# Running maxima sent through DRAM, decays through a small transpose, in a two-layer decoder step

## The edit

The four-row maxima `rM` are stored to a DRAM buffer and loaded back in two broadcast loads into the tile `EM`, on all 128 partitions; VectorE subtracts them from the mask there. The three bf16 parts, the constants and the four products fall away. The decays go through a transpose of four rows in place of a product, and VectorE adds the two halves. The mask has its own step behind the rotation (`rope`); TensorE waits for the reading of the small tokens (`tok_read`) where it waited for the mask. In a layer's last unit retention's weights are taken behind the second slice of output weights on VectorE. Some semaphores are merged.

```diff
+        def spread_maxima(sp, n):
+            sp.wait_ge(E["rows_scan"], keep(sp, n + 1))
+            sp.dma_start(maxima_d[:, :], rM).then_inc(E["m_spread"], 16)
+            sp.wait_ge(E["m_spread"], keep(sp, 48 * n + 16))
+            for o in range(2):
+                sp.dma_start(EM[:, 2 * o:2 * o + 2, :], maxima_d.rearrange("(i o) t -> o i t", o=2)[o].partition_broadcast(P)
+                             ).then_inc(E["m_spread"], 16)
...
             for p in range(NBLK):
                 keep_sample(p)
+                if p == (2 if layer else 3):
+                    spread_maxima(sp, N0)
...
             def unit(n, c, odd, attn, more):
                 if more:
+                    spread_maxima(sp, n)
                     next_x(n, c, "p_ready", n)
                     turn_probs(sp)
...
+                    spread_maxima(sp, n)
                     sp.wait_ge(E["p_ready"], n)
                     turn_probs(sp)
...
             def spread_rows(n):
                 pe.wait_ge(E["rows_ready"], n + 1)
-                for g in range(4):
-                    MM(T[1][:, g * P:(g + 1) * P], slot3[:, g, :], thirds[0:96, :], start=True, stop=True)
-                MM(T[0][:, P:P + 2], const4("parity"), dR, start=True, stop=True)
-                TR(T[0][:, 0:P], rowsP[:], ident).then_inc(E["tok_psum"], 1)
+                TR(T[0][:, 0:P], rowsP[:], ident)
+                TR(T[0][:, P:P + 4], decay_rows[:], ident[0:4, 0:4]).then_inc(E["tok_psum"], 1)
...
                 def due(k):
                     if k == KT - 1:
-                        pe.wait_ge(E["em_masked"], n + 1)
+                        pe.wait_ge(E["tok_read"], n + 1)
                         values_due(n)
...
-                pe.wait_ge(E["em_masked"], n + 1)
                 r_turn(n, T[1])
...
                 cp(cA, rA)
-                cp(thirds[32:36, :], second[:])
                 af(rE4, rA, ACT.Exp, bias=nML).then_inc(E["rows_exp"], 1)
...
                 rs_(V.tensor_tensor_scan(rM, rA, rA, mprev, ALU.max, ALU.max))
-                rs_(V.tensor_scalar(first_third, rM, -1.0, None, ALU.mult))
                 V.tensor_scalar(nML, rM[:, P - 1:P], -1.0, None, ALU.mult)
-                rs_(V.scalar_tensor_tensor(rest, rM, -1.0, first_third, ALU.mult, ALU.subtract))
-                V.tensor_tensor(rmt, rb, rM, ALU.add)
-                rs_(V.tensor_copy(second[:], rest))
-                rs_(V.tensor_tensor(last_third, rest, second[:], ALU.subtract))
-                V.memset(small_p[:, 114:115], 0.0).then_inc(E["rows_scan"], 1)
+                V.tensor_tensor(rmt, rb, rM, ALU.add).then_inc(E["rows_scan"], 1)
...
-                V.tensor_scalar(dR, const4("pair"), rE2[:, P - 1:P], None, ALU.mult).then_inc(E["rows_ready"], 1)
+                V.tensor_scalar(decay_rows[:], const4("parity"), rE2[:, P - 1:P], None, ALU.mult).then_inc(E["rows_ready"], 1)
...
-                V.tensor_copy(tok_p[:], T[0][:, 0:160].rearrange("p (q c) -> p q c", c=32)[:, :, 0:4])
-                V.tensor_tensor(EM, heads(T[1]), const("mask").unsqueeze(1).to_broadcast([P, 4, P]),
-                                ALU.add).then_inc(E["em_masked"], 1)
+                V.tensor_copy(tok_p[:], T[0][:, 0:160].rearrange("p (q c) -> p q c", c=32)[:, :, 0:4]
+                              ).then_inc(E["tok_read"], 1)
+
+            def m_mask(n):
+                dve.wait_ge(E["m_spread"], keep(dve, 48 * n + 48))
+                V.tensor_tensor(EM, const("mask").unsqueeze(1).to_broadcast([P, 4, P]), EM,
+                                ALU.subtract).then_inc(E["em_masked"], 1)
...
             def m_keys(n):
-                dve.wait_ge(E["em_masked"], n + 1)
+                dve.wait_ge(E["tok_read"], n + 1)
+                V.tensor_tensor(tdec, tdecays[:, 0::2], tdecays[:, 1::2], ALU.add)
...
                 tokens(n)
                 rope(n, NBLK * n + 4)
+                m_mask(n)
                 m_keys(n)
...
                 if not more:
-                    w_out_lo(dve, layer, range(0, 3))
+                    w_out_lo(dve, layer, range(0, 2))
+                    r_weights(n)
+                    w_out_lo(dve, layer, range(2, 3))
                     q_lo(n, NBLK * n + 7)
                     v_change_lo(n, odd)
-                    w_out_lo(dve, layer, range(3, 4))
-                    r_weights(n)
-                    w_out_lo(dve, layer, range(4, KT))
+                    w_out_lo(dve, layer, range(3, KT))
```

More of the change, by code:

```diff
@@ L85 @@
                      ("mask_s", 64), ("dmat_s", 256), ("inter_s", 4), ("tail_s", 4), ("full_s", 2),
-                     ("own", 8), ("own4", 4), ("one", 1), ("slot3", 256), ("past", 128), ("past_t", 32)])
+                     ("own", 8), ("own4", 4), ("one", 1), ("past", 128), ("past_t", 32)])
 C4, N4 = layout([("parity", 128), ("pair", 2), ("slot", 4), ("ones", 128), ("keep", 64), ("drop", 64),
@@ L128, in shape_constants @@
     put("one", np.ones(P))
[L129 to L133, removed]
     i = np.arange(P)
@@ L228, in build @@
         ps_d = nc.dram_tensor("ps_d", (TS, IN_COLS), F32, kind="Internal").ap()
+        maxima_d = nc.dram_tensor("maxima_d", (M_HEADS, CHUNK), F32, kind="Internal").ap()
         toep = nc.dram_tensor("toep", (A_HEADS, COPIES * TOEP), F32, kind="Internal")
@@ L279, in build @@
         rowsP = sb("rowsP", [P, P])
-        thirds = sb("thirds", [P, P], BF16)
-        second = sb("second", [4, P], BF16)
+        decay_rows = sb("decay_rows", [4, P])
         sm4 = sb("sm4", [4, 8])
@@ L369, in build @@
         ident_loaded, table_loaded = map(sem, ["ident_loaded", "table_loaded"])
-        toep_psum, toep_sb, toep_stored = map(sem, ["toep_psum", "toep_sb", "toep_stored"])
+        toep_made, toep_stored = map(sem, ["toep_made", "toep_stored"])
         def load_layer(eng, layer):
@@ L629, in build @@
                  "oT_psum", "oT_ready", "o_psum", "o_read", "mixa_ready", "proj_done", "proj_evac",
-                 "rows_psum", "rows_abs", "rows_ln", "rows_scan", "rows_exp", "rows_ready", "tok_psum", "em_masked",
+                 "rows_psum", "m_spread", "tok_read", "rows_abs", "rows_ln", "rows_scan", "rows_exp", "rows_ready", "tok_psum", "em_masked",
                  "em_ready", "mqk_psum", "mqk_ready", "mS_psum", "wM_ready", "m_inter_read", "kw_ready",
@@ L638, in build @@
         c_head = Chain("dve_head", 10, UNIT_STEPS)
-        c_rows = Chain("dve_rows", 9, UNIT_STEPS)
+        c_rows = Chain("dve_rows", 5, UNIT_STEPS)
         c_attn = Chain("dve_attn", 9, UNIT_STEPS)
@@ L675, in mix_count @@
             return 16 * (layer * MIX_TILES[mix_place(t)] + t // 3 + 1)
-        fgain_loaded = sem("fgain_loaded")
         c_tok = Chain("dve_tok", 2)
@@ L686, in build @@
         p_rows = mix_pair.rearrange("p (s h c) -> p s h c", s=2, h=A_HEADS)
-        tE2, tA, tE3, tE4, tdec = (tok_p[:, i, :] for i in range(5))
+        tE2, tA, tE3, tE4, tdecays = (tok_p[:, i, :] for i in range(5))
         sq = sc_xr2[:, 0:512]
@@ L700, in build @@
         rf, ri, rlf, rb = (EM[0:4, i, :] for i in range(4))
[L701 to L704, removed]
+        rab = rex
+        mprev, nML = sm4[:, 0:1], sm4[:, 1:2]
+        tdec = small_p[:, 120:122]
         def slot_banks(width):
@@ L762, in store_toeplitz @@
         def store_toeplitz(sp):
-            sp.wait_ge(toep_sb, 1)
+            sp.wait_ge(toep_made, 2)
             sp.dma_start(bass.AP(toep, 0, [[COPIES * TOEP, A_HEADS], [TOEP, COPIES], [1, TOEP]]),
@@ L877, in unit @@
                         sp.dma_start(final_g, A["final_norm_gain"].unsqueeze(0).partition_broadcast(P)
-                                     ).then_inc(fgain_loaded, 16)
+                                     ).then_inc(gain_loaded, 16)
                     for i, b in enumerate(("mqk", "mvo")):
@@ L922, in output_sp @@
             sp.wait_ge(E["h_ready"], NE)
+            sp.wait_ge(E["v_steps"], 4 * NE)
             load_mix(sp, layer, 1)
@@ L996, in start_pe @@
             pe.wait_ge(table_loaded, 32)
-            nc.tensor.matmul(B[0][0:A_HEADS, 0:TOEP], tab, oneh, start=True, stop=True).then_inc(toep_psum, 1)
+            nc.tensor.matmul(B[0][0:A_HEADS, 0:TOEP], tab, oneh, start=True, stop=True).then_inc(toep_made, 1)
         def prompt_transpose(pe, n):
@@ L1573, in prompt_act @@
                 block_sum(act, layer, 3)
-                act.wait_ge(toep_psum, 1)
-                cp(gt, B[0][0:A_HEADS, 0:TOEP]).then_inc(toep_sb, 1)
+                act.wait_ge(toep_made, 1)
+                cp(gt, B[0][0:A_HEADS, 0:TOEP]).then_inc(toep_made, 1)
                 block_hi(act, layer, 2)
@@ L1781, in start_dve @@
             V.memset(neg, MASKED)
-            V.memset(thirds[:], 0.0)
             V.memset(rowsP[:], 0.0).then_inc(E["cleared"], 1)
@@ L2400, in output_dve @@
             if last_layer:
-                dve.wait_ge(fgain_loaded, 16)
+                dve.wait_ge(gain_loaded, 16 * (DEPTH + 1))
             for at in range(2 * TILES):
```

## The program it belongs to

```python
b = jnp.cumsum(fc, axis=-1)                       # fc: log-sigmoid of the forget gate
d_log = jnp.where(causal, b[..., :, None] - b[..., None, :] + ic[..., None, :], -jnp.inf)
g = b + m[..., None]
m_t = jnp.maximum(g, jnp.max(d_log, axis=-1))     # running maximum, one per token and head
w_intra = jnp.exp(d_log - m_t[..., None]) * jnp.einsum('bhtd,bhsd->bhts', qc, kc)
...
decay = jnp.exp(b[..., -1] + m - m_new)           # one per head, scales the state
C_new = decay[..., None, None] * C + jnp.einsum('bhs,bhsd,bhse->bhde', w_s, kc, vc)
```

## The kernel as it stood

| what | value |
|---|---|
| median of 3 runs | 1962.51 us |
| the profiled execution | 1964.97 us, span 1963.2 us |
| granted TensorE clock, mean | 0.995 |
| TensorE busy | 1903.3 us, 97% |
| VectorE busy | 1666.1 us, 85% |
| ScalarE, GpSimd busy | 896.7 us, 303.7 us |
| chain that ended last | TensorE 68%, VectorE 19%, issue 6%, ScalarE 4%, DMA 2% |
| L1101, the four products, 32 chunks | 12.3 us busy |
| L1102, the product for the decays, 32 chunks | 12.1 us busy |
| TensorE's waits at L1154 (r_out) for L2141 (retention's weights) | 4.1 us, 3 times |
| TensorE's waits at L594 for L585 (low halves of input weights) | 5.2 us, 5 times |
| issue to landing, 300 to 346 us: x, 512 KB | 4.0 us |
| the same: a table half of the rotation, 32 KB | 2.0 us |
| the same: the turning of the probabilities | 5.5 us |
| VectorE's idle time, 300 to 346 us | 0.70 + 0.38 + 0.64 + 0.34 us, each behind ScalarE |

### Its profile

One profiled execution on the slowest core, in us unless ns is written; L12 is line 12 of the kernel. 1 busy time (PEld: TensorE's weight loads), 2 busy tenths in 40 slices (PEclk: granted clock), 3 DMA queues, 4 the chain that ended last, 5 costly groups with the idle time before them and its releaser, 6 DMA issues.

```text
span 1963.2 us, 38591 instructions
## 1 busy us (share of the span) xinstructions
PE 1903.3 (97%) x13950; PEld 1055.3 (54%) x13950; DVE 1666.1 (85%) x4128; ACT 896.7 (46%) x2374; POOL 303.7 (15%) x288
## 2 busy tenths in 40 slices
PE   6999999999999999999999999999999999999998
PEld 3555555555555555444455555555555555554443
DVE  7898999989998999665478989998998999988776
ACT  7844445544445446232166454445444444562100
POOL 3011111111111121020011111111111111111100
PEclk9999999999999999999999999999999999999999
DMA  9222222222222225897642223222222222358652
GB/s 338 59 45 52 63 51 51 51 51 64 59 51 51 51 54 146 173 251 187 188 153 63 52 57 68 51 51 51 51 57 59 55 61 51 92 148 193 158 151 97
DMA packets 303431, 184.17 MB, mean 94 GB/s; under 512 B 267847, under 2 KB 277000, under 8 KB 303180
## 3 DMA queue, kind: packets, MB, share of 16 engines
q1 hardware_dynamic: 287348, 151.36, 32.0%
q0 software_dynamic: 7424, 29.43, 4.4%
q10 hardware_dynamic: 8568, 2.18, 0.5%
HBM read 85.24 MB, written 41.06 MB: 64 GB/s over the span
## 4 chain that ended last, share of the span: by engine, by line
PE 68%; DVE 19%; issue 6%; ACT 4%; DMA 2%; POOL 1%; DVEq 0%; POOLq 0%; SPq 0%; ACTq 0%
PE J L594 43%; PE J L1362 12%; PE W L1024 2%; DMA ST<-ST 1%; PE W L1110 1%; PE J L1085 1%; ACT W L578 1%; PE W L1141 1%; DVE W L2012 1%; DMA W<-in_w_in 1%; DVE sc_xr L1933 1%; DVE W L585 1%; DVE W L1932 1%; PE W L1154 1%; PE T L1132 1%
## 5 line engine op out<-in xcount | busy, mean ns | idle before, releaser
L594 PE MATMUL J<-W,uT_mix 128*128 128x512 f16 (+2 forms) x3072 | 608.2, 355 | 6.1 <-DVE W L585 4.8
L594 PE MATMUL J<-W,x_mix 128*128 128x512 f16 (+2 forms) x3072 | 603.9, 353 | 4.2 <-issue 2.8
L594 PEld LDWEIGHTS J<-W,uT_mix 128*128 128x128 f16 x3072 | 296.0, 99 | 276.7 <-issue 11.0
L594 PEld LDWEIGHTS J<-W,x_mix 128*128 128x128 f16 x3072 | 295.7, 98 | 271.0 <-issue 6.9
L1481 ACT ACTIVATE PB<-J,out_scale 128x512 f32<-128x512 f32 (+2 forms) x224 | 132.4, 591 | 245.5 <-PE J L594 237.0
L1362 PE MATMUL J<-W,EM_qkR_mix 128*128 128x512 f16 x480 | 115.3, 379 | 0.0
L1451 ACT ACTIVATE ST<-ST,small 128x1024 f16<-128x1024 f32 x32 | 36.8, 1149 | 150.7 <-DVE small L1984 150.7
L2478 POOL TENSOR_TENSOR ST<-HH,ge 128x512 f32<-128x512 f32 x32 | 41.4, 1293 | 403.6 <-DVE HH L1921 403.6
L2487 POOL TENSOR_TENSOR ST<-ST,ge 128x512 f32<-128x512 f32 x32 | 67.8, 2120 | 223.6 <-DVE ST L1968 223.6
L1445 ACT ACTIVATE sc_xr<-sc_xr,small 128x128 f32<-128x128 f32 x256 | 98.6, 386 | 0.0
L1362 PE MATMUL J<-W,x_mix 128*128 128x512 f16 x400 | 97.7, 383 | 0.0
(11 more groups left out here) (489 smaller groups left out, 3471.3 us busy)
## 6 DMA issues: line engine op xcount, KB each, us to landing
W<-in_w_in POOLq DMA_DIRECT2D x8, 2048.0 KB, 10.6
mix_d<-ST SPq DMA_DIRECT2D x32, 512.0 KB, 2.6
sc_xr<-in_x_prompt SPq DMA_DIRECT2D x20, 512.0 KB, 4.0
sc_xr<-x SPq DMA_DIRECT2D x20, 512.0 KB, 3.8
ST<-in_w_in POOLq DMA_DIRECT2D x4, 2048.0 KB, 12.1
W<-in_w_out SPq DMA_DIRECT2D x4, 2048.0 KB, 8.0
PB<-in_x_prompt SPq DMA_DIRECT2D x6, 512.0 KB, 4.3
x<-PB SPq DMA_DIRECT2D x6, 512.0 KB, 4.6
```

The source lines that it names most:

```text
L594: mm = nc.tensor.matmul(out, stationary(k, a), moving[:, k, b, :], start=(k == 0 and n == 0), stop=(k == KT - 1 and n == 2))
```

## Measured

Change in run time: +0.82%.

The changed kernel takes 1976.02 us (median of 4 runs, 1974.99 to 1976.24) against 1962.8 us for the kernel before in the same comparison: a ratio of 1.0082, 95% interval 1.0064 to 1.0099. It is slower by about 13 us, where 1956 us was forecast. Its profiled execution took 1974.99 us, with a span of 1973.2 us and a mean granted clock of 0.993.

What follows compares the result with a forecast made beforehand. The prediction took TensorE to bound the kernel where the change acts. It summed 3 us from some 28 units and 3.5 us from the last and first units: 1962.5 - 6.5 = 1956 us, range 1944 to 1973.

Steps and rivals of the forecast that it cites:

- TensorE paces the units before, and loses 0.32 us per unit of products: TensorE, never idle in a 45.62 us unit, drops four bf16 products: 0.32 us per chunk, at most 10.2 us over 32.
- VectorE saves about 1.1 us by not splitting into thirds: VectorE, L2036 to the end of L2042: of 1.55 us about 0.45 stay, so some 1.1 us go per unit.
- The turning will land late and VectorE will wait for it: SyncE's queue: turning of the probabilities issued 0.6 us later, landing at 311.0 to 311.7; VectorE's L1958, at 311.19 before, waits.
- VectorE's own cycle becomes 45.3 to 46.0 us, so 0.1 us is gained in each unit: VectorE's cycle per unit against TensorE's 45.3 us; 0.1 us gained in each of some 28 units, 3 us.
- Another 3.5 us from the first and last units, mostly the wait at r_out for retention's weights: Last and first units: 3.5 us gained, mostly from the 4.1 us that r_out waits for retention's weights.
- The strongest way to the other side: Loads crowd the turning by a further 0.7 us; VectorE's cycle 46.2 us, 28 units lose 0.6 each, about 1975; slower: 0.30.

## Afterwards

### Why the prediction was wrong

The main cause of the measured outcome is that the route of the maxima through DRAM makes the turning of the probabilities late. The store, the wait for its landing and the two loads stand ahead of it in SyncE's queue: the queue stands still 1.18 us per unit, and the loads lengthen the turning from 5.5 to 6.7 us. It lands 1.07 us after VectorE is ready for it, and VectorE's round grows until TensorE waits for it. With the two loads kept, from constant rows, and only the store and its landing left out, the kernel took 1949.27 us, 0.9950 of the kernel before, and its units 45.11 us instead of 45.88. With the store made twice, the units took 47.03 us and the kernel 1.0238 of the kernel before. So the standing still is shown to cost the time from both sides, as long as the loads stand behind it. That the store alone, without the loads, would cost nothing is an estimate; it was not run.

- **TensorE paces the units before, and loses 0.32 us per unit of products.** Right in direction, incomplete in two ways. With the whole route left out and the rest of the change kept, the units went from 45.58 to 45.14 us and the kernel to 0.9914. The spreading step fell by 0.43 us, from 0.79 to 0.36, since the small transpose took 0.15 us where the product for the decays had taken 0.31 and had been expected to cost the same. And TensorE was not alone at this pace: with the products kept and only the small transpose put in, the units stayed at 45.59 us, as TensorE then waited for VectorE's four-row step.
- **VectorE saves about 1.1 us by not splitting into thirds.** Right where it was looked for: from the scan's start to the last of the four-row steps it took 2.06 us before and takes 0.85 after. But VectorE then comes to the rotation earlier, while GpSimd works on the gates, and the rotation's products take 2.59 us per unit instead of 2.13 (77.6 against 64.0 us over 30 units). That gave back 0.45 us and was not foreseen; in the changed kernel the wait for the turning would have taken it anyway.
- **The turning will land late and VectorE will wait for it.** Right, in mechanism and in place. The forecast landing was 9.8 to 10.5 us after the scan's start of 301.22 us (311.0 to 311.7 us on the axis of the trace before); it was 10.25. That it fell inside is in part luck, as its two parts missed in opposite directions. The issue was forecast 0.6 us later; counted from the scan it came at 3.55 us instead of 3.70, mostly since the store let the queue go on after 1.18 us and not after 2. And the turning took 1.2 us longer, where the range left at most 0.7 us for that.
- **VectorE's own cycle becomes 45.3 to 46.0 us, so 0.1 us is gained in each unit.** This is the step that failed. The bounds held the 45.88 us measured. The sum took their lower half, a gain of 0.1 us, without a reason for it, where a cycle of 45.88 is a loss of 0.30 us: over 28 units 8.4 us lost instead of 3 won. The middle of those bounds, 45.65 us, was no shorter than the 45.62 us read for a unit before, so that a gain did not follow from the forecast's own numbers. With the landing as measured they give the loss: it would be at 311.47 us on that axis, 0.28 us behind the 311.19 us at which VectorE's step started before.
- **Another 3.5 us from the first and last units, mostly the wait at r_out for retention's weights.** This term failed too in the changed kernel, where the last units take 3.22 and 1.71 us longer than before. In layer 0 the 2 KB store waits 5.0 us behind 4 MB of output weights, and TensorE then waits 2.52 us for the values. The forecast had not looked at the queue there. The term was not empty in itself: with the earlier place of the weights and the small transpose alone, the products kept, the trace shows each last unit 2.0 us shorter, of which 0.7 us went to the next wait; the times (1.0005, interval 0.9983 to 1.0028) can neither show nor rule out so little.
- **The strongest way to the other side** was the loads crowding the turning by a further 0.7 us, with a cycle of 46.2 us and 1975 us. The time came out at 1976 us, with a cycle of 45.88 us and last units that lost; that the two times are so near is luck. The crowding alone was not enough: with the loads in place and no store the turning took 6.8 us and VectorE hardly waited.

Moving the route away from SyncE does not save it. With the same store and loads issued by ScalarE the turning hardly held VectorE up any longer, but ScalarE's exponentials and the maxima did, and the kernel took 1.0138 of the kernel before. The round trip was paid for in both queues that were tried; an order of the work that might hide it was not.

### What to carry to other kernels

Where two engines run at nearly the same pace, taking work from the first wins only as much as the second has slack, so write down the second one's round, waits included, before summing; if the forecast's bounds straddle the old period, take their middle and not the end that one hopes for. A small store that the same queue must see landed before its next issue holds everything behind it in that queue for the landing. It costs what goes beyond the time at which those transfers could have been issued anyway, so ask when each was ready and which has a reader without slack. A wait that is removed on a stretch with several near-critical engines is worth only what the next wait leaves of it.

### What the runs showed of the hardware

**A small store's landing is not a constant.** From the issue of the 2 KB store to the next issue behind its landing it took 1.18 us in a quiet unit, and 5.0 us behind 4 MB of loads in the same queue.

**VectorE and GpSimd slow each other, and the one that starts second pays.** In the kernel after, GpSimd's product of gates runs beside the rotation; in the kernel before, where both came later, VectorE's first product of the rotation ran beside it. GpSimd after, then GpSimd and VectorE before:

```profile
305.62 1.74 POOL L2486 TENSOR_TENSOR ge<-ge,PB 128x512 f32<-128x512 f32 x1 [7.22 <-DVE ge L1893]
```

```profile
307.53 1.27 POOL L2482 TENSOR_TENSOR ge<-ge,PB 128x512 f32<-128x512 f32 x1 [8.53 <-DVE ge L1892]
```

```profile
308.06 1.29 DVE L2061 TENSOR_TENSOR ST<-PB,ropet 128x512 f32<-128x512 f32 x1
```

Before, GpSimd started first: its product took 1.27 us, and VectorE's L2061 beside it 1.29 us. After, L2061 started first, 0.07 us ahead of GpSimd, and took 0.68 us; GpSimd's product took 1.74 us, and VectorE's next two (L2064), which started while it ran, 2.02 us against 0.94 us before. Over 32 calls GpSimd's mean went from 1.27 to 1.68 us. The Trainium skill ("SBUF — State Buffer", section "SBUF: two separate sides") says that VectorE, on operations with two SBUF inputs, and GpSimd take one shared pair of ports in turns and not together; these rows agree, as each time the one that started second got longer.

**A standstill of TensorE can be paid twice.** In the last unit of layer 0 TensorE was busy 2.63 of 6 us, and the granted clock of the stretch behind it fell (kernel after; us, busy time of each engine with instructions, then the granted clock, DMA share and GB/s):

```profile
775.00:781.00 6.00, 2.63 (x51) 1.84 (x51) 5.84 (x9) 3.41 (x11) 1.57 (x2) 1.00 0.00 1
781.00:785.00 4.00, 3.92 (x16) 2.59 (x17) 3.19 (x13) 1.32 (x3) 0.16 (x1) 0.57 0.00 0
```

A clock of 0.57 over the stretch means that TensorE spent most of it at the lower of its two levels. The block of 24 products that began there took 6.08 us; before, where TensorE was busy 3.62 of the 5 us ahead, the clock stayed at 1.00 and the same block took 5.35 us. The runs of the kernel without the route spread with the clock as well: 1937.44 us at a mean of 0.998, 1953.95 us at 0.993.
